# An encoder block on eight cores: a norm row turned by TensorE, and the order of the splits around two norms

**Profiler page.** One profiled execution on the slowest core, in us unless ns is written; L12 is line 12 of the kernel. 1 busy time (PEld: TensorE's weight loads), 2 busy tenths in 40 slices (PEclk: granted clock), 3 DMA queues, 4 the chain that ended last, 5 costly groups with the idle time before them and its releaser, 6 DMA issues. The chain is left out here.

```text
span 776.3 us, 9951 instructions; the slowest of 8 cores (772.7 to 776.3 us)
## 1 busy us (share of the span) xinstructions
PE 730.2 (94%) x3664; PEld 599.3 (77%) x3664; DVE 624.1 (80%) x805; ACT 419.8 (54%) x600; POOL 200.6 (26%) x272
## 2 busy tenths in 40 slices
PE   2999999999999999999999999998899998699996
PEld 2998878888887887878888666886677786478885
DVE  3747988879799787997878977787787878789986
ACT  5554275544525245252452565865576665487874
POOL 1000303308143181431814584300112112000000
PEclk9999999999999999999999999999999999799998
DMA  8825211221212312253122176749032329679990
GB/s 239 235 91 165 81 57 54 72 92 54 90 40 87 98 54 87 44 146 92 55 90 40 57 205 194 230 139 307 16 114 103 136 82 270 218 217 344 330 327 28
DMA packets 29583, 104.38 MB, mean 134 GB/s; under 512 B 3936, under 2 KB 4320, under 8 KB 29408
## 3 DMA queue, kind: packets, MB, share of 16 engines
q1 hardware_dynamic: 28512, 100.61, 40.4%
q0 software_dynamic: 1024, 3.15, 2.8%
HBM read 102.17 MB, written 1.57 MB: 134 GB/s over the span
## 5 line engine op out<-in xcount | busy, mean ns | idle before, releaser
L197 DVE TENSOR_TENSOR w_lo<-w_raw,w_hi 128x1024 fp32r<-128x1024 f32 x116 | 148.5, 1312 | 57.0 <-ACT w_hi L193 56.2
L207 PE MATMUL proj<-hT,w_hi 128*128 128x512 f32 x384 | 156.8, 408 | 0.0
L208 PE MATMUL proj<-hT,w_hi 128*128 128x512 f32 x384 | 151.6, 395 | 0.0
L209 PE MATMUL proj<-hT,w_lo 128*128 128x512 f32 x384 | 151.1, 393 | 0.0
L193 ACT ACTIVATE w_hi<-w_raw 128x1024 fp32r<-128x1024 f32 x116 | 118.6, 1054 | 59.1 <-PE proj L209 42.7
L743 DVE SCALAR_TENSOR_TENSOR conv_sum<-conv_in,vec,conv_sum 128x1024 f32<-128x1024 f32 x96 | 128.9, 1343 | 3.4
L207 PEld LDWEIGHTS proj<-hT,w_hi 128*128 128x128 f32 x384 | 72.2, 188 | 17.6 <-issue 1.7
L208 PEld LDWEIGHTS proj<-hT,w_hi 128*128 128x128 f32 x384 | 72.3, 188 | 17.2 <-issue 1.7
L209 PEld LDWEIGHTS proj<-hT,w_lo 128*128 128x128 f32 x384 | 72.2, 188 | 16.7
L531 POOL TENSOR_TENSOR conv_in<-conv_in,vec 128x14 f32<-128x14 f32 x48 | 12.2, 253 | 265.8 <-ACT conv_in L638 265.8
L692 ACT ACTIVATE conv_sum<-conv_sum 128x1024 f32<-128x1024 f32 x24 | 25.5, 1062 | 73.1 <-DVE conv_sum L743 72.9
(11 more groups left out here) (376 smaller groups left out, 1731.5 us busy)
## 6 DMA issues: line engine op xcount, KB each, us to landing
w_raw<-in_stream SPq DMA_DIRECT2D x124, 512.0 KB, 5.3
w_raw_ahead<-in_stream SPq DMA_DIRECT2D x49, 512.0 KB, 8.8
n_x<-in_x SPq DMA_DIRECT2D x8, 512.0 KB, 9.4
group_rows<-in_rows POOLq DMA_DIRECT2D x8, 256.0 KB, 4.9
scratch_y<-y_off POOLq DMA_DIRECT2D x8, 128.0 KB, 2.7
probs<-scratch_y SPq DMA_DIRECT2D x1, 1024.0 KB, 8.8
tail_post_row<-in_rows SPq DMA_DIRECT2D x2, 512.0 KB, 13.8
n_row<-in_rows SPq DMA_DIRECT2D x1, 512.0 KB, 7.9
```

Of the source, the lines that this page charges most:

```text
L197: self.nc.vector.tensor_tensor(self.lo_of(n)[:], self.raw_of(n)[:], self.hi_of(n)[:].bitcast(F32), ALU.subtract).then_inc(self.lo_done, 1)
L207: pe.matmul(out, a[0], b[0], start=start, stop=False)
L208: pe.matmul(out, a[0], b[1], start=False, stop=False)
L209: return pe.matmul(out, a[1], b[0], start=False, stop=stop)
```

**Old kernel.**

| what | value |
|---|---|
| runs | 778.43, 779.74, 788.27 us; median 779.74 |
| profiled execution | 777.82 us |
| its span, slowest core | 776.3 us (cores: 772.7 to 776.3) |
| TensorE, matmuls | 730.2 us busy, 94% |
| TensorE, weight loads | 599.3 us, 77% |
| VectorE | 624.1 us, 80% |
| ScalarE | 419.8 us, 54% |
| GpSimd | 200.6 us, 26% |
| read from HBM | 102.17 MB |

**Task.**

```
h = rms_norm(x, norm_mix_pre)
z, xbc, dt, q_lat, kv_lat, k_rope, gates = split(h @ w_in)
y_ssm = grouped_norm((ssd_fwd + ssd_bwd + D * x) * silu(z)) @ w_ssm_out
y_mla = attention(rms_norm(q_lat) @ w_q_b, rms_norm(kv_lat) @ w_kv_b, k_rope) @ w_mla_out
mixed = (sigmoid(g_ssm) * y_ssm + sigmoid(g_mla) * y_mla) @ w_out
x = x + rms_norm(mixed, norm_mix_post)
hm = rms_norm(x, norm_mlp_pre)
ff = square(relu(hm @ w_up)) @ w_down
x = x + rms_norm(ff, norm_mlp_post)
```

**Change tried.** Five parts.

1. In the first norm the row comes as 128x8 (channel k * 128 + partition; a new input `norm_row`, 4 KB) on ScalarE's DMA queue, and TensorE spreads it over the partitions with eight transpositions of a column repeated 128 times, into the PSUM buffer of the second block. The first block is normed from there; ScalarE then copies it to SBUF for the others. The four first tiles are loaded and split in 704 columns only. Loads stand in another order, the splits of tiles 0 to 3 all at p = 0, and the second block is transposed after the first block's product. A Sqrt of zeros at the start loads ScalarE's table.
2. Unread products: TensorE multiplies `ident` with itself into `q_ps` (twice, six and eight times) in the first norm, and `attT` with itself into `acc[1]` (nine times) between the w_out products and the norm's transposition. Nothing reads them.
3. Tiles T_MLA + 6 and + 7 are split ahead of `split_out` of the last pair.
4. x * pre_row and pre_row * post_row move from GpSimd to VectorE, after the low part of tile T_OUT + 6.
5. The square and the two weightings of the first column half stand ahead of the split of tile T_FF + 2, the table load after tile T_OUT + 7; the weighting of the second half stands after the first half's product.

Beside that the semaphore `c_joined` is replaced by the count of VectorE's own steps.

```diff
     def load(self, queue, n):
         if n < T_DEEP:
...
-            queue.dma_start(self.raw[n % RAW][:], self.stream[n]).then_inc(self.loaded[n % RAW], 16)
+            cs = self.filled(n)
+            queue.dma_start(self.raw[n % RAW][:, cs], self.stream[n][:, cs]).then_inc(self.loaded[n % RAW], 16)
...
+def keep_busy(pe, spare, rows, moving, times):
+
+    for _ in range(times):
+        pe.matmul(spare, rows, moving, start=True, stop=True)
...
             load_x(0)
-            sp.dma_start(row[:], ap["rows"][R_NORM:R_NORM + D_MODEL].partition_broadcast(P)).then_inc(row_loaded, 16)
-            w.load(sp, 0)
+            for n in range(3):
+                w.load(sp, n)
             load_x(1)
-            for n in range(1, 4):
-                w.load(sp, n)
+            w.load(sp, 3)
             load_x(2)
...
+            act.dma_start(row_cols[:], ap["norm_row"]).then_inc(row_loaded, 16)
+            act.wait_ge(consts, 1)
+            nc.scalar.activation(roots[:, 0:1], roots[:, 0:1], ACT.Sqrt)
...
-                if p:
+                if p > 1:
                     copy_hi(p - 1)
-                for n in KV_SPLITS.get(p, ()):
-                    w.split_hi(act, n)
+                if p == 0:
+                    for n in (0, 1):
+                        w.split_hi(act, n)
+                    copy_hi(0)
+                    for n in (2, 3):
+                        w.split_hi(act, n)
+                    act.wait_ge(row_spread, 1)
+                    nc.scalar.activation(row[:], turned[1][:], ACT.Copy).then_inc(row_copied, 1)
...
-            pe.wait_ge(consts, 3)
+            def spread_row():
+
+                for k in range(KT):
+                    last = pe.transpose(turned[1][:, k * P:(k + 1) * P], row_cols[:, k:k + 1].to_broadcast([P, P]), ident[:])
+                last.then_inc(row_spread, 1)
+
+            pe.wait_ge(consts, 4)
+            keep_busy(pe, q_ps[:, 0:P], ident[:], ident[:], 2)
+            pe.wait_ge(row_loaded, 16)
+            spread_row()
+            keep_busy(pe, q_ps[:, 0:P], ident[:], ident[:], 6)
             turn(0)
             for p in range(TT):
-                if p + 1 < TT:
+                if 0 < p < TT - 1:
                     turn(p + 1)
+                if p == 0:
+                    keep_busy(pe, q_ps[:, 0:P], ident[:], ident[:], 8)
                 kv(p)
+                if p == 0:
+                    turn(1)
...
-            for n in range(T_MLA + len(EARLY) + 1, T_MLA + HL + 2):
+            for n in range(T_MLA + len(EARLY) + 1, T_MLA + HL + 4):
                 w.split_hi(act, n)
             split_out(PAIRS - 1)
...
-        @block.gpsimd
-        def _(pool):
...
-            nc.gpsimd.tensor_tensor(mixed_x[:], x[:], pre_row[:], ALU.mult).then_inc(mixed_x_done, 1)
...
-            for n in range(T_MLA + HL + 2, T_END):
+            for n in range(T_MLA + HL + 4, T_END):
+                if n == after_tile(T_FF - 1):
+                    act.wait_ge(half_done, 2)
+                    square(0, 0, acc[2])
                 w.split_hi(act, n)
...
+                if n == T_OUT + KT - 1:
+                    nc.scalar.activation(root[:, 0:1], gate_mla[:, 0:1], ACT.Sqrt)
                 if n == after_tile(T_FF - 1):
-                    nc.scalar.activation(root[:, 0:1], gate_mla[:, 0:1], ACT.Sqrt)
-                    act.wait_ge(half_done, 2)
-                    square(0, 0, acc[2])
...
+                if n == after_tile(T_FF - 1):
+                    dve.wait_ge(mixed_x_done, 2)
+                    weigh(0, 0, pre_row, mixed_w, mixed_w_done)
+                    weigh(0, 0, post_row)
                 w.split_lo(dve, n)
+                if n == T_OUT + KT - 2:
+                    dve.wait_ge(row_in, 32)
+                    dve.wait_ge(x_in, 16)
+                    nc.vector.tensor_tensor(mixed_x[:], x[:], pre_row[:], ALU.mult).then_inc(mixed_x_done, 1)
+                    dve.wait_ge(mixed_x_done, 1)
+                    nc.vector.tensor_tensor(pre_row[:], pre_row[:], post_row[:], ALU.mult).then_inc(mixed_x_done, 1)
...
+            for _ in range(9):
+                pe.matmul(acc[1][:, 0:HALF], attT[0][:, 0, :], attT[0][:, 0:HK, :], start=True, stop=True)
             turn(HM, mixed, hm_done, (1, 2))
```

More of the change, by code:

```diff
@@ L166, in deepen, with filled @@
         self.hi_deep, self.lo_deep = longer(hi, self.hi, T_HALVES), longer(lo, self.lo, T_HALVES)
+    def filled(self, n):
+        return slice(0, 2 * KV_W if n < T_QLAT else KT * P)
     def load(self, queue, n):
@@ L192, in split_hi @@
             act.wait_ge(self.used, n - HL_DEEP + 1)
-        self.nc.scalar.activation(self.hi_of(n)[:], self.raw_of(n)[:], ACT.Copy).then_inc(self.hi_done, 1)
+        cs = self.filled(n)
+        self.nc.scalar.activation(self.hi_of(n)[:, cs], self.raw_of(n)[:, cs], ACT.Copy).then_inc(self.hi_done, 1)
     def split_lo(self, dve, n):
         dve.wait_ge(self.hi_done, n + 1)
-        self.nc.vector.tensor_tensor(self.lo_of(n)[:], self.raw_of(n)[:], self.hi_of(n)[:].bitcast(F32),
+        cs = self.filled(n)
+        self.nc.vector.tensor_tensor(self.lo_of(n)[:, cs], self.raw_of(n)[:, cs], self.hi_of(n)[:, cs].bitcast(F32),
                                      ALU.subtract).then_inc(self.lo_done, 1)
@@ L221, in stage_norm @@
         x_in = [sb(f"n1_x{s}", [P, D_MODEL]) for s in range(4)]
-        squares, row = sb("n1_squares", [P, D_MODEL]), sb("n1_row", [P, D_MODEL])
+        squares, row, row_cols = sb("n1_squares", [P, D_MODEL]), sb("n1_row", [P, D_MODEL]), sb("n1_row_by_channel", [P, KT])
         h = [sb(f"n1_h{s}", [P, D_MODEL]) for s in range(2)]
@@ L228, in stage_norm @@
         x_loaded = [sem(f"n1_x_loaded{s}") for s in range(4)]
-        row_loaded, consts = sem("n1_row_loaded"), keep["consts"]
+        row_loaded, row_spread, row_copied, consts = sem("n1_row_loaded"), sem("n1_row_spread"), sem("n1_row_copied"), keep["consts"]
         sums_done, means_done, roots_done, rstd_done = sem("n1_sums"), sem("n1_means"), sem("n1_roots"), sem("n1_rstds")
@@ L235, in stage_norm @@
         LAST = T_SLOT + SLOT_COUNT[0]
-        KV_SPLITS = {0: (0,), 1: (1, 2, 3)}
         def cols(p):
@@ L268, in _ @@
         def _(pool):
+            nc.gpsimd.memset(roots[:], 0.0).then_inc(consts, 1)
             nc.gpsimd.memset(ident[:], 0.0).then_inc(consts, 1)
             nc.gpsimd.memset(tri[:], 1.0).then_inc(consts, 1)
-            pool.wait_ge(consts, 2)
+            pool.wait_ge(consts, 3)
             nc.gpsimd.affine_select(out=ident[:], in_=ident[:], compare_op=ALU.not_equal, fill=1.0, base=0,
@@ L333, in _ @@
                 if p == 0:
-                    dve.wait_ge(row_loaded, 16)
+                    dve.wait_ge(row_spread, 1)
+                if p == 1:
+                    dve.wait_ge(row_copied, 1)
                 if p >= 2:
                     dve.wait_ge(turned_done, p - 1)
-                nc.vector.scalar_tensor_tensor(out=h[p % 2][:], in0=x_in[p % 4][:], scalar=rstd[:, cell], in1=row[:],
-                                               op0=ALU.mult, op1=ALU.mult).then_inc(h_done, 1)
-                if p:
+                nc.vector.scalar_tensor_tensor(out=h[p % 2][:], in0=x_in[p % 4][:], scalar=rstd[:, cell],
+                                               in1=row[:] if p else turned[1][:], op0=ALU.mult, op1=ALU.mult).then_inc(h_done, 1)
+                if p > 1:
                     split(p - 1)
-                for n in KV_SPLITS.get(p, ()):
-                    w.split_lo(dve, n)
+                if p == 0:
+                    for n in (0, 1):
+                        w.split_lo(dve, n)
+                    split(0)
+                    for n in (2, 3):
+                        w.split_lo(dve, n)
             split(TT - 1)
@@ L352, in turn @@
                 pe.wait_ge(h_done, p + 1)
+                if p == 1:
+                    pe.wait_ge(row_copied, 1)
                 if p >= 2:
@@ L455, in stage_ssd @@
         turned_mm, tok_done, left_done = sem("unit_turned"), sem("tok_done"), sem("left_done")
-        c_part, c_joined, c_conv, cT_done, bT_done, z_done = sem("c_cross_copied"), sem("c_parts_joined"), sem("c_conv"), sem("cT_done"), sem("bT_done"), sem("z_done")
+        c_part, c_conv, cT_done, bT_done, z_done = sem("c_cross_copied"), sem("c_conv"), sem("cT_done"), sem("bT_done"), sem("z_done")
         gate_sum, gate_done = sem("gate_sum"), keep["gate_done"]
@@ L552, in weigh @@
                 last.then_inc(xs_done, 1)
-            pool.wait_ge(keep["consts"], 8)
+            pool.wait_ge(keep["consts"], 9)
             pool.wait_ge(keep["vec_loaded"], 16)
@@ L865, in slot @@
             def slot(s):
+                nonlocal conv_steps
                 u = s - 1
@@ L915, in slot @@
                         last = nc.vector.tensor_scalar(c_in[:, cols], c_in[:, cols], vec[:, mask:mask + 1], None, ALU.mult)
-                    last.then_inc(c_joined, 1)
+                    last.then_inc(conv_step, 1)
+                    conv_steps += 1
```

(11 more changed lines are left out.)

12 lines of the change are left out of this document (1 added, 11 removed).

**Forecast.** TensorE, busy 730.2 of 776.3 us, was taken as the bound, so only its waits and slow stretches pay. Start 1.5 plus tail 2.3 make 3.8: 777.8 to 774.0, plus 1.2 to the median, 775.2; range 772.2 to 778.6.

**Effect.** About level: a run takes 0.49% less time than it did.

The changed kernel takes 776.62 us in the median of 21 runs (lowest 774.47), the kernel before 780.05 us in 21 runs of the same series (lowest 777.89). The ratio of undisturbed runs is 0.9951, with a 95% interval of 0.9935 to 0.9967: 3.8 us less, between 2.6 and 5.1. This is faster by more than the measurement is uncertain, and well within 2%. In some executions of either kernel the cores of one die show a lower granted clock and take longer; the medians count them, the ratio leaves them out. Predicted were 775.2 us and no change by 2%; 776.62 lies 1.4 above the forecast and inside the range.

The account below looks back on a forecast made before the run.

Parts of the forecast that it names:

- Start: Up to the second key/value product, kv(1): starts at 22.25, 2.0 us earlier; 1.5 gained after 0.5 for the clock.
- The clock: TensorE's idle times of 0.5, 1.3 and 0.4 us before kv(1): up to 1.6 lost if its clock falls, 0.5 taken.
- Two tiles early: Tail, tiles M6 and M7 split earlier: VectorE starts the merge at 647.15 instead of 648.88, 1.7 us.
- Row products: Tail, w_out tiles: 2.95 us come back without GpSimd, two VectorE products take 2.55, net 0.4; clock fall costing 1.4 expected.
- Norm: Tail, last product to the norm's transposition: 2.8 us instead of 4.17; turn at 670.5, 3.2 earlier.
- Nine unread products: Tail, between 667.7 and the norm's turn at 670.5: 2.0 us at high clock, 3.4 at low, at worst 0.6 late.
- F3: Tail, split of the fourth tile from T_FF on, the tail's result: done at 679.4 instead of 682.5, 3.1 us earlier.
- The fall behind it: After TensorE's new idle time ahead of F3, the clock may drop: 0 to 1.4 us lost, 0.8 taken.
- Tail in all: 643 to 683 us, merge to F3, and the clock just after: 2.3 us gained, bounds 1.4 and 4.4.
- The first, that the clock stays high: Rival, 18%: no fall at kv(1), O7 or F3; start gains 2.0, tail 4.4; 771.4 us, as median 772.6.
- the second, that the row comes late: Rival, 12%: norm row lands 8.2 us after issue; start loses 0.7, tail gains 2.3; 776.2 us, as median 777.4.
- the slow one: Rival, 5%: low clock lasts through kv(1); 4.9 us lost in the start, 1.9 gained in the tail; median 782.0.

**Why the prediction was right, and where not, by its own steps.**

**Start: 1.5 gained; the slowest cores show 1.74, the mean 0.81.** The chain was read nearly to the end: kv(0) 14.5, measured 14.45; x1's square 15.5, 15.89; turn(1) 18.9, 19.02; kv(1) 22.25, 22.48. Three terms were off. *The loads*: w0, w1, w2 and x1 were to land by 12.1 and w3 by 13.4; x1 came at 13.35 and w3 at 14.26. ScalarE waited 1.65 for w1 and 0.47 for w3, and the latter is the 0.4 by which the square, and 0.2 by which kv(1), is late. *The row*: forecast to be spread at 8.4, it was at 8.89, and held the first tile up 0.51; but the second weight tile, at 11.26, was later, and nothing of it reached kv(0). *The clock*: 0.5 was taken for a fall in the idle times ahead of kv(1). There was none on seven cores. Core 5 had it:

```profile
18.54 3.70 PE L385 MATMUL n_turned<-ident,n_h 128*128 128x128 f32 x16 [1.72 <-DVE n_h L360]
```

Sixteen transpositions in 3.70, where the other cores need 1.09 for eight. The wait of 1.72 ahead does not decide it alone: core 6 has one of 1.72 there too, and 1.09 behind it. Its kv(0) had started first of all, at 12.13, and its kv(1) came second to last, at 22.86: TensorE was through early and waited longer for the second tile.

What the prediction did not see is the spread over cores. It compared with core 4, which has the latest kv(1) of all (24.22; the others from 22.04). The metric is the slowest core, so this is the right one for the maximum of that execution; but as the gain of the change it is high, and the mean of 0.81 says so. In the mean kv(0) starts 2.7 earlier (16.5, now 13.8), and most of that is given back up to kv(1): the splits and the copy of the row now stand ahead of the second block's square, which moved from 13.15 to 15.89.

**Two tiles early: 1.7; measured 1.69** on each core.

**Row products: net 0.4, less the same fall as before.** The three low halves took 3.50, as forecast. The two products took 2.40 where 2.55 was written, the wait 2.57 where 3.0 was. Where neither kernel's clock fell, the stretch went from 17.96 to 17.42, 0.54. But "1.4 lost, as before" was wrong: before it was 0.8, now it is 1.56, so on the slowest core the move cost 0.23 instead of gaining. The step that failed is the sizing of the old fall by products that fit in the time, which leaves out that TensorE was waiting there for other reasons. GpSimd's product took 2.95, VectorE's 1.22, and VectorE's splits beside it 6.45 for three and now 3.50. The Trainium skill (SBUF — State Buffer, "SBUF: two separate sides") says that a VectorE operation with two inputs in SBUF and a GpSimd operation that reads SBUF exclude each other for a whole instruction. The trace agrees: of the three splits the first ends 1.07 us after GpSimd's first product ends (658.18 and 657.11), the second 1.08 after its second (661.53 and 660.45), where a split alone takes 1.22. The two took 1.97 and 3.42, in the kernel before:

```profile
656.21 1.97 DVE L197 TENSOR_TENSOR w_lo<-w_raw_ahead,w_hi 128x1024 fp32r<-128x1024 f32 x1 [0.26 <-ACT w_hi L193]
...
658.11 3.42 DVE L197 TENSOR_TENSOR w_lo<-w_raw_ahead,w_hi 128x1024 fp32r<-128x1024 f32 x1
...
657.18 3.27 POOL L1766 TENSOR_TENSOR tail_pre_row<-tail_pre_row,tail_post_row 128x1024 f32<-128x1024 f32 x1
```

**Norm: 4.17 to 2.8; measured 2.19** (667.23, the end of the last product, to 669.42). The waits between the small operations were put at 0.75 and are some 0.1. The second half's transposition was to start 0.8 after the first and starts 1.39 after it: weighting (0.69) and product (0.75) both stand between, and only one had been counted. It cost next to nothing, since before, at the low clock, the two halves' transpositions took 1.97 together and now they end 1.39 + 0.66 = 2.05 after the first begins: 0.08 more, which is the whole of 8.97 - 8.89. On cores 2 and 3 of the kernel before they took 1.48 and 1.63, and F3's split ended 8.34 and 8.50 after they began, against 8.83 or 8.84 on the others: the chain to F3's split hangs on the second half.

**Nine unread products: 2.0 us and not late; measured 2.21**, ending before the turn at 669.42. F0 to F2 went at the high clock, as forecast:

```profile
671.60:675.80 4.20, 4.20 (x18) 3.25 (x18) 2.84 (x5) 1.89 (x5) 0.00 (x0) 1.00 0.27 109
```

In the kernel before they took 0.63 us each, and still turn to F3 is no shorter now on the slowest cores. That this gain is hidden behind F3's split was said, and holds for core 4 and three others. On cores 0, 2, 5 and 6 it is not all hidden: there TensorE, not the split, was the last to come.

**F3: 3.1 earlier on the tail's own scale; measured 3.36** (from the last probabilities-values product: 39.20 before, 35.84 after). **The fall behind it: 0.8 taken of 0 to 1.4; measured 1.14** against core 4, and 1.6 of itself.

**Tail in all: 2.3, and 2.22 measured** on the slowest cores, by errors that cancel: 0.3 less at the row products, 0.6 more at the norm, 0.1 less up to F3, 0.3 less behind it.

**What was not in the sum** is the middle, "which only shifts": +0.93 on the slowest core. Together: -1.74 + 0.93 - 2.22 = -3.03 of span where 3.8 was forecast. The 1.2 from profiled execution to median was 1.65.

**The rivals.** The first, that the clock stays high, held in the start on seven cores, failed at O7 on seven and at F3 on five. Of the second, that the row comes late, the condition came true (landed by 6.92, it was to decide from 6.4 on) but not the price: it charged the delay to kv(1) in full, and a weight tile was behind it anyway. On cores 0, 2, 5 and 6 the row landed by 5.74. The row in pieces took 6.1 us from issue to use (0.81 to 6.92), between the 5.4 taken and the 8.2 of `positions`; by the rule quoted then on small pieces and shared engines 1.6 would have been gained in all, and 3.0 was, so it agrees in direction only. Of the slow one nothing was seen. The Trainium skill (TensorE: Matmul & The Clock Gate, "HAM oscillation") warns that TensorE's clock drops when it waits between bursts; the falls near 552, at O7 and at F3 agree, and that the same wait leaves one core in eight, or three in eight, at the high clock is what the rows add.

**What to carry to other kernels.**

Price a wait of TensorE with what comes after it: here a fall costs 1.5 to 1.6 us where everything behind the wait is ready, and half of that where the next tiles come one by one. So work that is moved in front of the last split of a row of tiles can turn a spread loss into a full one, even when it is shorter than what it replaces: the stretch of the w_out tiles grew by 0.50 in the mean. And where cores are independent, cut every core of both profiles at the same instructions before believing the slowest one: it told a gain of 1.74 in the start where the mean is 0.81.

**What had not been expected of the hardware.**

- A fall costs the same to a tenth in three unlike places (1.5 near 552, 1.56 at O7, 1.6 at F3), and after one and the same wait it comes on some cores only: seven of eight after 2.57, five after 2.46, five and six after 2.2, three of eight after 1.68 (the kernel before, in its w_out tiles), one of two after 1.72.
- At 11 us TensorE was at the high clock after nothing but transpositions and unread products of 128 columns, from 2.10 on, with one gap of 3.60 among them. The kernel before had 1.94 for eight transpositions at 10.77 and 0.64 for kv(0)'s first product.
- The normalised tile takes 1.28 us with its third operand in PSUM (L360, 9.00), as with it in SBUF.
